# Stick-breaking outputs of all eight heads in the rounded two-part form

**Profile.** One profiled execution on the slowest core, in us unless ns is written; L12 is line 12 of the kernel. 1 busy time (PEld: TensorE's weight loads), 2 busy tenths in 40 slices (PEclk: granted clock), 3 DMA queues, 4 the chain that ended last, 5 costly groups with the idle time before them and its releaser, 6 DMA issues.

```text
span 1287.4 us, 26188 instructions
## 1 busy us (share of the span) xinstructions
PE 1279.5 (99%) x10302; PEld 1274.4 (99%) x10302; DVE 875.7 (68%) x1103; ACT 703.6 (55%) x955; POOL 55.6 (4%) x48
## 2 busy tenths in 40 slices
PE   9999999999999999999999999999999999999998
PEld 8999999999999999999999999999999999999998
DVE  7766556878777776665576665568788877766653
ACT  6444446757777554444454444467678775544442
POOL 2000001000000010000010000010000000100000
PEclk9999999999999999999999999999999999999999
DMA  7655554554344555555545555545543445655552
GB/s 295 211 173 171 179 178 150 190 168 135 126 137 147 167 179 178 172 177 174 180 159 185 179 173 173 178 164 180 176 136 132 146 152 178 197 188 183 184 180 82
DMA packets 60705, 219.30 MB, mean 170 GB/s; under 512 B 6864, under 2 KB 6992, under 8 KB 60496
## 3 DMA queue, kind: packets, MB, share of 16 engines
q1 hardware_dynamic: 60192, 217.27, 50.8%
q10 hardware_dynamic: 432, 0.85, 0.2%
HBM read 217.04 MB, written 1.05 MB: 169 GB/s over the span
## 4 chain that ended last, share of the span: by engine, by line
PE 98%; DVE 1%; ACT 1%; DMA 0%; issue 0%; DVEq 0%; ACTq 0%
PE bank L1176 31%; PE bank L1178 31%; PE bank L1177 31%; PE bank L1332 1%; PE bank L1424 1%; PE bank L1321 1%; PE bank L1304 0%; PE bank L1462 0%; DMA raw<-stream 0%; PE bank L1457 0%; PE bank L1339 0%; PE bank L1131 0%; DVE w_lo L698 0%; PE bank L1322 0%; PE bank L1135 0%; PE bank L1133 0%
## 5 line engine op out<-in xcount | busy, mean ns | idle before, releaser
L698 DVE TENSOR_TENSOR w_lo<-raw,w_hi 128x1024 fp32r<-128x1024 f32 x407 | 510.6, 1261 | 262.5 <-ACT w_hi L423 257.3
L1176 PE MATMUL bank<-xh,w_hi 128*128 128x272 f32 (+1 forms) x2224 | 641.2, 288 | 0.0
L423 ACT ACTIVATE w_hi<-raw 128x1024 fp32r<-128x1024 f32 x407 | 427.8, 1057 | 381.4 <-PE bank L1178 380.4
L1178 PE MATMUL bank<-xh,w_lo 128*128 128x272 f32 (+1 forms) x2224 | 635.9, 286 | 0.0
L1177 PE MATMUL bank<-xl,w_hi 128*128 128x272 f32 (+1 forms) x2224 | 635.5, 286 | 0.0
L1177 PEld LDWEIGHTS bank<-xl,w_hi 128*128 128x128 f32 x2224 | 418.6, 188 | 0.0
L1176 PEld LDWEIGHTS bank<-xh,w_hi 128*128 128x128 f32 x2224 | 418.3, 188 | 0.0
L1178 PEld LDWEIGHTS bank<-xh,w_lo 128*128 128x128 f32 x2224 | 418.0, 188 | 0.0
L1178 PE MATMUL bank<-gh,w_lo 128*128 128x272 f32 (+1 forms) x1016 | 290.9, 286 | 0.0
L1176 PE MATMUL bank<-gh,w_hi 128*128 128x272 f32 (+1 forms) x1016 | 290.5, 286 | 0.0
L1177 PE MATMUL bank<-gl,w_hi 128*128 128x272 f32 (+1 forms) x1016 | 289.7, 285 | 0.0
(11 more groups left out here) (213 smaller groups left out, 750.2 us busy)
## 6 DMA issues: line engine op xcount, KB each, us to landing
raw<-stream SPq DMA_DIRECT2D x407, 512.0 KB, 3.3
table<-tables SPq DMA_DIRECT2D x1, 1424.0 KB, 8.7
out<-rv_gb SPq DMA_DIRECT2D x3, 256.0 KB, 2.6
gain_h<-tokens SPq DMA_DIRECT2D x2, 272.0 KB, 6.4
raw<-stream SPq DMA_DIRECT2D x2, 256.0 KB, 4.5
rv_gb<-squares SPq DMA_DIRECT2D x1, 384.0 KB, 8.2
gain_h<-tokens ACTq DMA_DIRECT2D x1, 300.0 KB, 4.3
gain_h<-tokens ACTq DMA_DIRECT2D x1, 272.0 KB, 5.2
```

Source lines behind the costliest of these rows:

```text
L423: eng.activation(w_hi[:, slot, :], raw[:, slot, :], ACT.Copy).then_inc(hi_ready, 1)
L698: eng.tensor_tensor(w_lo[:, slot, :], raw[:, slot, :], w_hi[:, slot, :].bitcast(F32), ALU.subtract).then_inc(lo_ready, 1)
L1176: pe.matmul(out, wh, hi, start=first, stop=False)
L1178: mm = pe.matmul(out, wl, hi, start=False, stop=last)
```

**Starting point.**

- median of 3 runs: 1289.11 us
- the profiled execution: 1289.24 us
- its span: 1287.4 us
- TensorE (PE) busy: 1279.5 us, 99%
- VectorE (DVE) busy: 875.7 us, 68%
- ScalarE (ACT) busy: 703.6 us, 55%
- GpSimd (POOL) busy: 55.6 us, 4%
- DMA, read: 217.04 MB

**Reference program.**

```python
z = jnp.einsum('bhqd,bhkd->bhqk', q_blk, kf) * scale
mask = ((kpos[None, :] < qpos[:, None]) & valid[None, :])[None, None]
log_1mb = jnp.where(mask, jax.nn.log_sigmoid(-z), 0.0)
acc = lax.cumsum(log_1mb, axis=3, reverse=True) - log_1mb
a = jnp.where(mask, jnp.exp(jax.nn.log_sigmoid(z) + acc), 0.0)
return jnp.einsum('bhqk,bhkd->bhqd', a, vf)
```

**Modification.** All eight heads take the form that heads 4 to 7 have. `sv` and STACKED go, `sv_parts` holds eight heads, and it is filled in both steps 30 and 32. ScalarE's L502 stands behind the exp for every head, and VectorE's pa_lo and the addition of the halves are done for every head. The scores of heads 1 and 2 wait for `pa_hi`, and the second turning of values waits for the first one's remainders. Shortened:

```diff
-        sv = sb("sv", [P, 2, D // 4])
-        sv_parts = sb("sv_parts", [P, 2, STACKED, 2, DK], F32R)
+        sv_parts = sb("sv_parts", [P, 2, HEADS, 2, DK], F32R)
...
-                        if k == 0:
-                            eng.activation(sv[:, :, :], bank[:, 6, :].rearrange("p (i f) -> p i f", i=2), ACT.Copy).then_inc(v_ready, 1)
-                        else:
-                            for m in range(2):
-                                eng.activation(value_part(m, False), turned_values(m), ACT.Copy).then_inc(sv_hi, 1)
+                        for m in range(2):
+                            eng.activation(value_part(k, m, False), turned_values(m), ACT.Copy).then_inc(sv_hi, 1)
+                        if k:
                             eng.activation(sv_tail[:, :], bank[:, 7, 3 * P:4 * P], ACT.Copy).then_inc(sv_tail_ready, 1)
...
                     if (s - SB0) % 2 == 1 and 0 <= hd < HEADS:
-                        if hd < STACKED:
-                            rounded_output(l, hd, qf)
-                        else:
-                            f0 = DK * (hd % 2)
-                            eng.wait_ge(sbo_done, l * HEADS + (hd + 1))
-                            eng.activation(so_low[f0:f0 + DK, qf:T], bank[DK - f0:2 * DK - f0, 7, qf:T], ACT.Copy).then_inc(so_low_ready, 1)
+                        f0 = DK * (hd % 2)
+                        eng.wait_ge(sbo_done, l * HEADS + (hd + 1))
+                        eng.activation(so_low[f0:f0 + DK, qf:T], bank[DK - f0:2 * DK - f0, 7, qf:T], ACT.Copy).then_inc(so_low_ready, 1)
...
                         eng.activation(pa[:, qf:], bank[:, 6, qf:SCORES], ACT.Exp).then_inc(pa_ready, 1)
-                        if hd >= STACKED:
-                            eng.activation(pa_hi[:, qf:], bank[:, 6, qf:SCORES], ACT.Exp).then_inc(pa_hi_ready, 1)
+                        eng.activation(pa_hi[:, qf:], bank[:, 6, qf:SCORES], ACT.Exp).then_inc(pa_hi_ready, 1)
...
                     hd = (s - SB0 - 3) // 2
-                    if (s - SB0) % 2 == 1 and STACKED <= hd < HEADS:
+                    if (s - SB0) % 2 == 1 and 0 <= hd < HEADS:
                         rounded_output(l, hd, qf)
...
-                    if (s - SB0) % 2 == 1 and STACKED <= hd < HEADS:
-                        eng.wait_ge(pa_hi_ready, l * STACKED + (hd - STACKED + 1))
+                    if (s - SB0) % 2 == 1 and 0 <= hd < HEADS:
+                        eng.wait_ge(pa_hi_ready, l * HEADS + (hd + 1))
                         eng.tensor_tensor(pa_lo[:, qf:], pa[:, qf:], pa_hi[:, qf:].bitcast(F32), ALU.subtract).then_inc(pa_split, 1)
...
-                    if (s - SB0) % 2 == 1 and STACKED <= hd < HEADS:
+                    if (s - SB0) % 2 == 1 and 0 <= hd < HEADS:
                         f0 = DK * (hd % 2)
-                        eng.wait_ge(so_added, l * STACKED + (hd - STACKED + 1))
-                        eng.wait_ge(so_low_ready, l * STACKED + (hd - STACKED + 1))
+                        eng.wait_ge(so_added, l * HEADS + (hd + 1))
+                        eng.wait_ge(so_low_ready, l * HEADS + (hd + 1))
                         eng.tensor_tensor(bank[f0:f0 + DK, 7, qf:T], bank[f0:f0 + DK, 7, qf:T], so_low[f0:f0 + DK, qf:T],
                                           ALU.add).then_inc(sbo_joined, 1)
-                    if s == 2 * (U_SV + 2):
-                        eng.wait_ge(sv_hi, 2 * l + 2)
+                    k = s // 2 - 1 - U_SV
+                    if s % 2 == 0 and 0 <= k < 2:
+                        eng.wait_ge(sv_hi, 4 * l + 2 * k + 2)
                         for m in range(2):
-                            eng.tensor_tensor(value_part(m, True), turned_values(m), value_part(m, False).bitcast(F32),
+                            eng.tensor_tensor(value_part(k, m, True), turned_values(m), value_part(k, m, False).bitcast(F32),
                                               ALU.subtract).then_inc(sv_split, 1)
...
-                            if k:
-                                pe.wait_ge(v_ready, l * 5 + first + k)
+                            if k and first:
+                                pe.wait_ge(sv_split, 4 * l + 2)
+                            elif k:
+                                pe.wait_ge(v_ready, l * 4 + k)
...
-                        if hd < STACKED:
-                            pe.wait_ge(pa_ready, l * HEADS + (hd + 1))
-                        else:
-                            pe.wait_ge(pa_split, l * STACKED + (hd - STACKED + 1))
+                        pe.wait_ge(pa_split, l * HEADS + (hd + 1))
...
-                        for part in (pa_hi, pa_lo) if hd >= STACKED else ():
+                        for part in (pa_hi, pa_lo):
...
-                        for i, (t0, _) in enumerate(TILES if hd < STACKED else ()):
-                            q = max(t0, qf)
-                            c = SEG[i] + q - t0
-                            mm = pe.matmul(bank[:, 7, q:T], sv[:, i, hd // 2 * P:(hd // 2 + 1) * P],
-                                           pa[:, c:c + T - q], start=(i == 0), stop=(i == 1))
...
                         elif hd:
-                            pe.wait_ge(pa_ready, l * HEADS + hd)
+                            pe.wait_ge(pa_hi_ready, l * HEADS + hd)
```

More of the change, by code:

```diff
@@ L83 @@
 WARM = 5
-STACKED = HEADS // 2
 KEPT_MASKS = 3
@@ L188, in twice, with value_part @@
             return ap[:, q0:T].unsqueeze(1).to_broadcast([P, 2, T - q0])
-        def value_part(m, low):
-            return sv_parts[:, :, m:STACKED:2, 1 - m if low else m, :]
+        def value_part(k, m, low):
+            return sv_parts[:, :, 4 * k + m:4 * k + 4:2, 1 - m if low else m, :]
         def turned_values(m):
-            return bank[:, 6, :].rearrange("p (i h f) -> p i h f", i=2, f=DK)[:, :, m:STACKED:2, :]
+            return bank[:, 6, :].rearrange("p (i h f) -> p i h f", i=2, f=DK)[:, :, m:4:2, :]
         def pair(n, q0):
@@ L1016, in mixer @@
                                           so_tail[f0:f0 + DK, TAIL * hd:TAIL * hd + TAIL],
-                                          ALU.add).then_inc(sbo_joined if hd < STACKED else so_added, 1)
+                                          ALU.add).then_inc(so_added, 1)
                     for branch, keys, queries in ((0, rk, sk), (1, sk, rk)):
@@ L1055, in mixer @@
                         if k:
-                            eng.wait_ge(v_ready, l * 5 + k)
+                            eng.wait_ge(v_ready, l * 4 + k)
                         eng.tensor_reduce(vsum[:, 0:2, :], turned, mybir.AxisListType.X, ALU.add).then_inc(v_summed, 1)
@@ L1404, in mixer @@
                         pe.wait_ge(key_tail_ready, 2 * l + 1)
-                        pe.wait_ge(v_ready, l * 5 + 4)
+                        pe.wait_ge(v_ready, l * 4 + 4)
                         tail_scores(5, rqz_tail).then_inc(ret_tail_scores, 1)
@@ L1456, in mixer @@
                                 c = SEG[i] + q - t0
-                                mm = pe.matmul(bank[:, 7, q:T], sv_parts[:, i, hd - STACKED, :, :].rearrange("p a f -> p (a f)"),
+                                mm = pe.matmul(bank[:, 7, q:T], sv_parts[:, i, hd, :, :].rearrange("p a f -> p (a f)"),
                                                part[:, c:c + T - q], start=(part is pa_hi and i == 0), stop=(part is pa_lo and i == 1))
-                        for i, (t0, _) in enumerate(TILES if hd < STACKED else ()):
-                            q = max(t0, qf)
-                            c = SEG[i] + q - t0
-                            mm = pe.matmul(bank[:, 7, q:T], sv[:, i, hd // 2 * P:(hd // 2 + 1) * P],
-                                           pa[:, c:c + T - q], start=(i == 0), stop=(i == 1))
                         mm.then_inc(sbo_done, 1)
@@ L1485, in mixer @@
                         pe.wait_ge(key_tail_ready, 2 * l + 2)
-                        pe.wait_ge(sv_split, 2 * l + 2)
+                        pe.wait_ge(sv_split, 4 * l + 4)
                         tail_scores(7, sqz_tail)
```

**Outcome.** About level: a run takes 0.28% more time than it did.

The changed kernel takes 1292.65 us (median of 9 runs, 1292.53 to 1292.89) against 1289.01 us before (9 runs, 1288.86 to 1289.32): ratio 1.0028, 95% interval 1.0019 to 1.0038. It is 3.64 us slower. The profiled execution took 1292.83 us, its span 1291.0.

What follows compares the result with a forecast made beforehand. TensorE, busy 99% of the span, was taken as the bound, with VectorE almost without room in the stick-breaking heads. +1.7 us (layer 0) and +2.4 (layer 1) made +4.1 on 1289.24: 1293.3 us, 8-in-10 range 1288.6 to 1295.8.

Steps and rivals of the forecast that it cites:

- the walk: Head-by-head reckoning of the engine queues through heads 0 to 3 in both layers; its own range 1291.6 to 1294.8 us.
- Head 0: TensorE already waits before head 1's sums pass, so the 0.22 us gain goes into that wait; pass stays at 350.62.
- Head 1, step 40: Layer 0: w_hi at 354.22, sums work at 357.51 by VectorE's queue with pa_lo; sums pass 0.86 us late.
- Head 2, step 42: Layer 0, worst place: ScalarE's copy waits for VectorE's addition until 362.81, w_hi 1.97 us late, sums pass 1.8 us late.
- Heads 3 to 7, layer 0: Head 3 gains 0.22 less about 0.1 us, 1.65 late; heads 4 to 7 about as before; about +1.7 us.
- Layer 1: Same walk, tighter: head 3's sums pass 2.25 us late, 0.22 us not gained afterwards; about +2.4 us.
- Step 30: Value tensors: two remainders on VectorE ahead of the retention head's decay; between 0 and 1.7 us in all, taken as 0.
- The signs that were named: Profile signs: step 42 copy about 4 us later, w_hi about 2, TensorE waits of 0.7 to 1.7 us at heads 1 and 2.
- A: Rival: only the shorter output-pass matmuls of heads 0 to 3 count, 8 x 0.22 us off, 1287.5 us; chance 0.05.
- B: Rival: new work absorbed, heads 0 to 3 run like 4 to 7; layer 1 gains nothing; 1288.7 us; chance 0.15.
- C: Rival: backlog lasts, head 3's copy late too or step 30's decay ends last; another 1 us per layer, 1295.3; chance 0.10.
- the rule that the prediction took from the Trainium skill: Find the engine with highest occupancy and optimize it first; by it the sum would be TensorE's 1.8 us gain alone.

Runs made afterwards that it cites:

- short_query_lo: Changed kernel, but the query remainders that VectorE forms at step 42 cover 16 columns instead of all; 1290.68 us.
- join_first: Changed kernel, same work, but VectorE adds the output's remainder half right behind the tail's addition, ahead of query remainders and weight split, for all heads; 1291.83 us.
- short_pa_lo: Changed kernel, but the remainders pa_lo of heads 0 to 3 are formed over 16 columns only; 1291.83 us.
- before_pa_lo_early: Kernel before the change, with pa_lo of its heads 4 to 7 formed one step earlier, ahead of the previous head's output remainder; 1287.90 us.
- spread_q41: The kernel spread, with ScalarE's rounded copies of the last heads' queries at step 41 instead of 40, behind that step's w_hi and Ln; 1287.81 us.
- splits_behind: spread_q41 with weight splits behind heads' own work in odd steps of heads 2 to 7; 1286.96 us. Control (kernel before, pa_lo early, same splits): 1287.68 us.
- spread: Changed kernel with pa_lo one step earlier, halves added ahead of the weight split, half of step 42's query remainders moved to step 44; 1288.85 us.

**Why the prediction was right.**

**Direction and size.** Forecast 1293.3, measured 1292.65: a loss of 3.64 us for 4.1. The step that carries it, a rounded copy on ScalarE held by an addition that stands behind other work in VectorE's queue, and the next piece's w_hi and the next head's exp and ln held behind that copy, is shown by the trace as far as the copy (L500, 1.03 us idle for L1033) and w_hi (1.67 us later than before), and by short_query_lo, which takes away what stands in the queue and gets 1.97 us back. One link was missing. I let VectorE wait at step 43 for w_hi alone; the chain that ended last goes from the copy to the output's remainder (L908) and the retention work (L976) and only then to the split, at 364.10. By w_hi it would have been 364.04. That the walk came out right without this path is luck: the two paths happen to lie 0.06 us apart. join_first shows that they are two, for there w_hi comes 1.00 us earlier and the sums only 0.41.

**Head 0, nothing gained.** Right: the pass is shorter, and TensorE reaches the same 350.62 with a longer wait.

**Head 1, step 40.** Mechanism right, size too large: 0.48 us late for 0.86. I added whole lengths of instructions, which made ScalarE's part 0.29 us too long and VectorE's 0.09. VectorE starts the next instruction before the one in front is over (0.35 us from L871 to L891 for a length of 0.43), and ScalarE's L500 came 0.40 us behind pa_hi, not 0.55. w_hi came at 353.93 for 354.22, the sums work at 357.13 for 357.51. That this VectorE queue and not ScalarE's chain ended last is borne out by short_pa_lo (0.48 to 0.26).

**Head 2, step 42.** The addition ended at 362.52 (forecast 362.81), w_hi started at 362.98 (363.28), the sums work at 365.85 (366.2): 1.39 us late for 1.8, most of the difference brought along from head 1.

**Heads 3 to 7, layer 0.** Forecast +1.7 at the end, measured 1.41; the gain of head 3 (0.12) was as reckoned, and the later heads give back 0.14 for 0.05. **Layer 1.** 1.79 at head 3 for 2.25, 2.05 at the end for 2.4: the same error, and the same structure (the gain of head 3 is not kept). That pa_lo makes the sums of the later heads late there is shown by before_pa_lo_early, which has head 7's output pass 0.77 us earlier.

**Step 30.** I took 0 out of a range of 0 to 1.7 us; it is 0.16. The remainders (L1039) push the decay to an end of 310.72, TensorE's pass that needs it stood at 310.79, and it runs 0.95 us instead of 0.87 [L1424 before, L1418 after]. So close to the limit it isn't free. The two errors, 0.64 us too much in the heads (4.1 for 3.46) and 0.16 too little here, partly cancel.

**The signs that were named.** The copy came 3.99 us later and w_hi 1.67, for about 4 and 2. From head 1's sums pass to head 3's it is 17.20 us in layer 0 and 16.83 in layer 1, for 17.6 and 17.3. Before head 3's output pass there is no wait, and from it to the next sums pass 1.60 us. TensorE's waits for pa_lo before the output passes of heads 1 and 2 are there but smaller than the 0.7 to 1.7 us that I named: 0.18 and 0.53 us in layer 0, 0.35 and 0.65 in layer 1. Part of the lateness goes into the wait before the sums pass, which the matmul rows do not show.

**The rivals.** A (the matmuls alone) and B (absorbed) fall with the result; C (the backlog lasts beyond head 3) with the table: from head 3 to head 7 the lag grows by 0.02 us in layer 0 and 0.26 in layer 1. What A, and with it the rule that the prediction took from the Trainium skill (Perfetto Trace Analysis, Identifying the Most-Contended Engine), leaves out is that here 1.8 us of shorter TensorE work were bought with 8.2 us on VectorE and 6.4 on ScalarE, which have that much in the whole and not in this stretch. Even with the queues put in order the best kernel is only 0.72 us below its control, some 0.5 of it by the form of the change, not 1.8.

**My expectations of the reordered kernels** were all too good by 0.1 to 1.0 us. I followed the loop that ended last and sized the one behind it too short or not at all: the VectorE backlog in join_first (named there, but 0.15 us a layer too short), ScalarE's loop in layer 1 in spread_q41, the mask copy in splits_behind. No run says why spread came out 0.85 us above what I expected.

**What to carry to other kernels.**

Before moving work from a saturated engine to ones with a fair average load, read their load in the very periods where the work lands, and walk the loop once around in queue order; add start-to-start distances and not lengths. When a copy on one engine comes to wait for an operation of another, what costs is not the operation but what stands in front of it there and behind the copy here. And time the kernel before with the same reordering: here some two thirds of what the reordering of pa_lo gave (1.24 of 1.89 us) had nothing to do with the change. A control should take over every order that the other kernel has; that of splits_behind did not.

**What the runs showed that was not expected.**

A group of matmuls whose operands become ready just as it is due took longer though its start was not late: at step 30 the group of four took 0.95 us for 0.87 at a start of 310.79 against 310.85, and the next matmul came 0.70 us after its start for 0.61. That the nearness of the operands is the cause is inferred, no run moves them alone. A sums pass that waited lasts 0.46 us against 0.35, and the next matmul comes 0.29 us after its start for 0.19. So in these rows a wait of TensorE costs about 0.1 us beyond the wait itself, which the prediction had reckoned with for waits and not for step 30.
